# The norms between stages taken by halves of the tokens, with the blocks on either side of them

**Trace summary.** How to read it: one execution, slowest core, us unless ns; L and a number is a source line. 1 busy time by engine, 2 the same in 40 slices (tenths; PEclk the granted TensorE clock), 3 DMA queues, 4 the chain that set the end, 5 groups by cost and what they waited for, 6 DMA issues and landing times.

```text
span 3078.5 us, 33756 instructions
## 1 busy us (share of the span) xinstructions
PE 2826.4 (92%) x13053; PEld 2274.7 (74%) x13053; DVE 1421.9 (46%) x2742; ACT 1107.7 (36%) x2075; POOL 991.5 (32%) x669
## 2 busy tenths in 40 slices
PE   5999999599999999999979998678898999999998
PEld 4777877488787887888867755446686888888886
DVE  5444444446454464453544467979524211212224
ACT  5111112344344433443443557854524212122122
POOL 2222232354434344343422444231223323233231
PEclk7999999899999999999989998899999999999998
DMA  5332332322222222222221220000111111111111
GB/s 201 89 82 69 83 96 62 106 70 69 57 65 61 57 69 57 57 69 57 62 77 41 73 60 14 8 1 1 62 48 35 42 55 52 45 55 37 55 40 68
DMA packets 302777, 185.22 MB, mean 60 GB/s; under 512 B 11742, under 2 KB 296986, under 8 KB 301338
## 3 DMA queue, kind: packets, MB, share of 16 engines
q1 hardware_dynamic: 301466, 178.88, 19.9%
q10 hardware_dynamic: 1152, 4.19, 0.4%
HBM read 169.77 MB, written 13.28 MB: 59 GB/s over the span
## 4 chain that ended last, share of the span: by engine, by line
PE 76%; DVE 11%; issue 3%; POOL 3%; ACT 3%; DMA 2%; SPq 1%; DVEq 0%; POOLq 0%; ACTq 0%
PE psum L1289 64%; PE psum L1405 3%; PE psum L1354 2%; DVE top_t L1872 2%; DVE work_t L1874 2%; DMA w_raw_t<-in_conv_w_in 1%; POOL w_lo_t L2356 1%; PE psum L1383 1%; PE psum L1527 1%; DVE w_raw_t L1589 1%; PE psum L1422 1%; PE psum L1497 1%; PE psum L1344 1%; DVE w_raw_t L1586 1%; SPq L2455 1%
## 5 line engine op out<-in xcount | busy, mean ns | idle before, releaser
L1289 PE MATMUL psum<-h_hi_t,w_hi_t 128*128 128x512 f32 x2576 | 1048.6, 407 | 75.2 <-POOL w_lo_t L2356 47.9
L1289 PE MATMUL psum<-h_hi_t,w_lo_t 128*128 128x512 f32 x2576 | 1018.5, 395 | 0.0
L1289 PE MATMUL psum<-h_lo_t,w_hi_t 128*128 128x512 f32 x2576 | 1017.4, 395 | 0.0
L2356 POOL TENSOR_TENSOR w_lo_t<-w_raw_t,w_hi_t 128x1024 fp32r<-128x1024 f32 (+4 forms) x223 | 484.0, 2170 | 1639.2 <-ACT w_hi_t L2031 1639.2
L1289 PEld LDWEIGHTS psum<-h_hi_t,w_hi_t 128*128 128x128 f32 x2576 | 492.8, 191 | 189.0 <-issue 55.8
L1289 PEld LDWEIGHTS psum<-h_hi_t,w_lo_t 128*128 128x128 f32 x2576 | 491.7, 191 | 107.4
L1289 PEld LDWEIGHTS psum<-h_lo_t,w_hi_t 128*128 128x128 f32 x2576 | 492.8, 191 | 98.1 <-issue 0.5
L2031 ACT ACTIVATE w_hi_t<-w_raw_t 128x1024 fp32r<-128x1024 f32 (+4 forms) x223 | 211.5, 949 | 525.0 <-DMA w_raw_t<-in_conv_w_in 245.2
L1671 DVE SCALAR_TENSOR_TENSOR x_t<-psum,mod_t,x_t 128x512 f32<-128x512 f32 x128 | 95.9, 750 | 304.9 <-PE psum L1289 304.8
L2147 ACT ACTIVATE prob_t<-prob_t,stat_t 128x256 f32<-128x256 f32 (+2 forms) x192 | 88.2, 460 | 241.3 <-DVE stat_t L1753 241.3
L1718 DVE TENSOR_TENSOR rot_t<-psum,cos_t 128x512 f32<-128x512 f32 x96 | 66.1, 689 | 209.8 <-PE psum L1289 191.8
(11 more groups left out here) (260 smaller groups left out, 3904.3 us busy)
## 6 DMA issues: line engine op xcount, KB each, us to landing
w_raw_t<-in_dil_w_in SPq DMA_DIRECT2D x64, 512.0 KB, 4.3
w_raw_t<-in_ada_w SPq DMA_DIRECT2D x48, 512.0 KB, 5.6
w_raw_t<-in_f_w_in SPq DMA_DIRECT2D x44, 512.0 KB, 3.8
w_raw_t<-in_conv_w_in SPq DMA_DIRECT2D x32, 512.0 KB, 4.5
w_raw_t<-in_w_mod SPq DMA_DIRECT2D x32, 512.0 KB, 5.6
w_first_t<-in_w_mod SPq DMA_DIRECT2D x8, 1024.0 KB, 14.0
x_park<-x_t SPq DMA_DIRECT2D x2, 4096.0 KB, 12.0
x_t<-x_park SPq DMA_DIRECT2D x16, 512.0 KB, 6.1
```

The source lines that it names most:

```text
L1289: done = e.matmul(bank_of(room), wp[:, s, k, :], ap[:, k, half_of(h)], start=(k == 0 and i == 0), stop=(k == kt - 1 and i == 2))
L2356: e.tensor_tensor(w_lo[:, s, 0:kt, :], w_raw[:, n % RAW, 0:kt, :], w_hi[:, s, 0:kt, :].bitcast(F32), ALU.subtract).then_inc(*up("w_lo", n))
```

**Timings so far.**

| what | before |
|---|---|
| time, median of 3 runs | 3075.14 us (3074.67 to 3078.99) |
| profiled execution, its own time | 3080.3 us |
| its span | 3078.5 us |
| TensorE matmuls busy | 2826.4 us, 92% |
| VectorE, ScalarE, GpSimd busy | 1421.9, 1107.7, 991.5 us |
| mean granted clock of TensorE | 0.956 |
| DMA moved | 185.22 MB, mean 60 GB/s |

**Computes.**

```python
def rms_norm(x, g, eps):                                   # first block; rmsnorm in the second is the same
    return x * lax.rsqrt(jnp.mean(x * x, axis=-1, keepdims=True) + eps) * g

# first block, stage i of 2
mod = silu(c) @ w_mod[i] + b_mod[i]; shift, scale, gate = split(mod, 3)
h = rms_norm(x, norm_g[i]) * (1 + scale) + shift
x = x + gate * (short_conv_mixer, dilated_mixer)[i](h)     # each ends in  y @ w_out
x = rms_norm(x, final_g)
# second block
sh_m, sc_m, gt_m, sh_f, sc_f, gt_f = split(silu(c_2) @ ada_w + ada_b, 6)
x = x + gt_m * dsa_mixer(rmsnorm(x, g_mix) * (1 + sc_m) + sh_m)
x = x + gt_f * conv_ffn(rmsnorm(x, g_ffn) * (1 + sc_f) + sh_f)
return rmsnorm(x, g_final)
```

**Patch.** Last and first blocks of a stage are taken in pairs, ordered by halves. `last_pair` takes the last two blocks of a stage, both on the first half, then on the second, with the token sums and the spread of the first half between them; `first_pair` puts the norm of the first half ahead of the last eviction, and the first two blocks of the next stage on it ahead of those on the second half. At the end the gain is multiplied in on ScalarE (`x_g`), the tiles are turned unnormed, and the root is multiplied in where they are evicted. A square root on a constant stands ahead of each last pair. The table and mask loads of the dilated stage come ahead of the 4 MB copy of x, which waits for the last eviction in place of the norm; the third rope block comes ahead of the first modulation blocks; the look-ahead reaches one item further. The adds of squares and the diagonals are written with scalar_tensor_tensor in place of tensor_tensor.

```diff
@@ -263,9 +263,10 @@
         ropes = [Item(w_in, (G_RATES * n + g) * HEADS + hd) for g in range(G_RATES) for n in range(2)]
         mods = [Item(ada_w, 6 * hd + n, False) for n in range(2 * G_RATES)]
         if hd == 0:
-            items += ropes[:2] + mods[:2]
-        for n in range(2 if hd == 0 else 0, 2 * G_RATES):
-            items += [ropes[n], mods[n]]
+            items += ropes[:3] + mods[:2] + [ropes[3]] + mods[2:4] + [ropes[4], mods[4], ropes[5], mods[5]]
+        else:
+            for n in range(2 * G_RATES):
+                items += [ropes[n], mods[n]]
@@ -411,7 +412,7 @@
 
     def look_ahead(self):
         n = self.n_taken - 1
-        while self.n_split < min(n + 3, len(self.items)) and not any(
+        while self.n_split < min(n + 4, len(self.items)) and not any(
                 self.items[m].split for m in range(n + 1, self.n_split)):
@@ -484,6 +488,115 @@
                         make()
             self.look_ahead()
 
+
+
+    def load_all(self):
+        while self.load_next():
+            pass
+
+    def norm_sums(self, tag, h):
+        self.token_sums(tag, 0, h)
+        if tag == "dil":
+            self.token_sums(tag, 1, h, "second_sum")
+        self.add("root", tag, 0, h, D)
+        if tag == "dil":
+            self.add("second_root", tag, h)
+
+    def norm_spread(self, tag, h):
+        return self.spread(tag, 2 if tag == "dil" else 0, h, ("xn", tag, h, KD - 1))
+
+    def last_pair(self, ring, source, tag):
+
+
+        self.add("sqrt_ahead", tag)
+        blocks = [self.take_block() for _ in range(2)]
+        self.load_all()
+        kt, rooms, room = self.items[blocks[0]].kt, {}, None
+
+        def mul(j, h, k0, k1):
+            if k0 == 0:
+                rooms[j, h] = self.take(ring, *self.read_by("out", (tag, KD - 2 + j), h))
+            self.add("mul", blocks[j], h, k0, k1, rooms[j, h], source)
+
+        def out(j, h):
+            self.add("out", tag, KD - 2 + j, blocks[j], h, rooms[j, h])
+            self.after_product("out", (tag, KD - 2 + j), h)
+
+        for j in range(2):
+            mul(j, 0, 0, kt)
+        for j in range(2):
+            out(j, 0)
+        mul(0, 1, 0, 4)
+        self.norm_sums(tag, 0)
+        if kt > 4:
+            mul(0, 1, 4, kt)
+        self.slot_free[self.slot[blocks[0]]] = ("product", blocks[0], 1)
+        if tag == "ffn3":
+            out(0, 1)
+            mul(1, 1, 0, kt)
+            return blocks[1], rooms[1, 1], None
+        self.hand_on()
+        self.load_all()
+        if kt < KD:
+            mul(1, 1, 0, kt)
+            room = self.norm_spread(tag, 0)
+            out(0, 1)
+        else:
+            room = self.norm_spread(tag, 0)
+            out(0, 1)
+            mul(1, 1, 0, kt)
+        self.slot_free[self.slot[blocks[1]]] = ("product", blocks[1], 1)
+        return blocks[1], rooms[1, 1], room
+
+    def first_pair(self, ring, tag, left, gain_col, shift_col):
+
+        src, which, (n_out, room_out, room) = ("h", tag), 2 if tag == "dil" else 0, left
+
+        turns = [(0, 0, 4), (1, 0, 4), (0, 4, KD), (1, 4, KD)] if tag == "conv1" else [(0, 0, 5), (0, 5, KD), (1, 0, 2), (1, 2, KD)]
+        rooms = {}
+
+        def mul(h, j, k0, k1):
+            n = blocks[j]
+            if k0 == 0:
+                rooms[h, n] = self.take(ring, *self.first_read_by(tag, j, h))
+            self.add("mul", n, h, k0, k1, rooms[h, n], src)
+            if (h, j, k1) == (1, 0, KD):
+                self.slot_free[self.slot[n]] = ("product", n, 1)
+                self.hand_on()
+                self.load_all()
+
+        steps = self.norm_steps(tag, 0, gain_col, shift_col, which, room)
+        for step in steps[:5]:
+            step()
+        self.hand_on()
+        self.load_all()
+        blocks = [self.take_block() for _ in range(2)]
+        self.add("out", tag, KD - 1, n_out, 1, room_out)
+        steps[5]()
+        self.after_product("out", (tag, KD - 1), 1)
+        for step in steps[6:]:
+            step()
+        mul(0, *turns[0])
+        if tag == "conv1":
+            mul(0, *turns[1])
+            self.norm_sums(tag, 1)
+            mul(0, *turns[2])
+        else:
+            self.norm_sums(tag, 1)
+            mul(0, *turns[1])
+            mul(0, *turns[2])
+        room = self.norm_spread(tag, 1)
+        mul(0, *turns[3])
+        for step in self.norm_steps(tag, 1, gain_col, shift_col, which, room):
+            step()
+        for turn in turns:
+            mul(1, *turn)
+        return blocks, rooms
+
+    def first_read_by(self, tag, j, h):
+        role, key = {"conv1": ("rope", (0, j)), "dil": ("lat_c", (j,)), "lat": (("ffn_u", "ffn_v")[j], (0,))}[tag]
+        return self.read_by(role, key, h)
+
     def read_by(self, role, key, h):
 
...
@@ -495,6 +608,8 @@
             tag, d, squares = key[0], key[1], OUT_SQUARES.get(key[0], ())
             for which, scaled in enumerate(squares):
                 self.square(tag, which, h, d, scaled)
+            if tag == "ffn3":
+                self.add("x_g", d, h)
         if role == "lat_c":
...
-        rooms = [self.spread(tag, 0, h, ("xn", tag, h, KD - 1)) for h in range(NH)]
-        for h in range(NH):
-            self.norm_half(tag, h, gain_col, shift_col, 0, rooms[h])
+    def norm_steps(self, tag, h, gain_col, shift_col, which, room):
+
+        tiles = {}
+
+        def step(k):
+            if k < KD:
+                tiles[k], after = self.wide("h_lo_g" if k % 2 else "h_lo_v", tag, h, k)
+                self.add("norm_high", tag, h, k, gain_col, shift_col, which, room, tiles[k], after)
+            if k:
+                self.add("norm_low", tag, h, k - 1, shift_col, tiles[k - 1])
+
+        return [lambda k=k: step(k) for k in range(KD + 1)]
 
 
...
-        self.add("leave_conv")
-        self.hand_on()
-        wide_banks = self.all_rooms = self.ring([(b,) for b in range(8)])
-        self.modulated_norm("conv1", KD, 3 * KD)
-        while self.load_next():
-            pass
+        self.add("load_rope")
+        opened = self.first_pair(self.all_rooms, "conv1", self.left, KD, 3 * KD)
         self.add("enter_dilated")
         self.all_rooms = banks
...
-                    modulation(6 * KD)
-                    modulation(6 * KD + 1)
                     continue
                 for n in range(2):
+
+                    for c in (2 * g + n,) if hd else ((), (), (0, 1), (2, 3), (4,), (5,))[2 * g + n]:
+                        modulation(6 * KD + 6 * hd + c)
...
+        opened = self.first_pair(ring, "dil", self.left, 2 * KD, 6 * KD)
+        self.add("enter_latent")
+        self.evict_pair(opened[0], [("lat_c", (0,)), ("lat_c", (1,))], opened[1])
+        rooms = [self.spread("dil", 0, h, ("x_first", h, KD - 1)) for h in range(NH)]
         for h in range(NH):
             for k in range(KD):
-                self.add("first_norm", h, k, rooms_r[h])
-
-    def latent(self):
-        ring = self.all_rooms = self.ring([(b,) for b in range(8)])
-        src = ("h", "dil")
-        self.add("enter_latent")
-        while self.load_next():
...
             self.later(None, lambda h=h: sums(0, h))
         self.product(ring, src, "lat_k")
+        self.add("park_first")
...
     def end(self):
-        ring = self.all_rooms = self.ring([(b,) for b in range(8)])
-        self.add("enter_end")
-        for h in range(NH):
-            self.token_sums("ffn3", 0, h)
-            self.add("root", "ffn3", 0, h, D)
-            room = self.spread("ffn3", 0, h, ("x_last", h, KD - 1))
-            for k in range(KD):
-                self.add("last_norm", h, k, room)
-            for i in range(4 * h, 4 * h + 4):
-                for u in range(2):
-                    self.add("turn_out", i, u, self.take(ring, "o_rows_a" if u else "o_rows_v", i))
-                self.add("store", i)
+
+        ring, (n, room, _) = self.all_rooms, self.left
+
+        def turn(i, u):
+            self.add("turn_out", i, u, self.take(ring, "o_rows_a" if u else "o_rows_v", i))
+
+        self.add("out", "ffn3", KD - 1, n, 1, room)
+        self.after_product("out", ("ffn3", KD - 1), 1)
+        for i in range(3):
+            for u in range(2):
+                turn(i, u)
+            self.add("store", i)
+        self.norm_sums("ffn3", 1)
+        for i in range(3, NT):
+            for u in range(2):
+                turn(i, u)
+            self.add("store", i)
         self.add("finish")
 
...
-            if tag == "x":
-                return [("x_in", NT - 1, k // 4)]
-            return [("x_out", tag, k, h) for h in range(NH)]
+        def x_written(tag, k, h):
+
+            return ("x_in", NT - 1, k // 4) if tag == "x" else ("x_out", tag, k, h)
 
         def square_of(tag, which, h, k):
...
@@ -1607,8 +1703,8 @@
                         q.wait_ge(*at("square", tag, which, h, k))
                         if k > 1:
                             q.wait_ge(*at("sum_sq", tag, which, h, k - 1))
```

(120 more changed lines are left out.)

13 lines of the change are left out of this document (4 added, 9 removed).

**Outcome.** The kernel needs nearly the same time, 0.28% less.

| | before | after |
|---|---|---|
| time, median | 3074.9 us (6 runs, 3072.94 to 3078.99) | 3067.08 us (6 runs, 3061.46 to 3072.12) |
| ratio after / before | | 0.9972, 95% interval 0.9962 to 0.9983 |
| profiled execution, its own time | 3080.3 us | 3061.46 us |
| its span | 3078.5 us | 3059.7 us |
| mean granted clock of TensorE | 0.956 | 0.964 |

The kernel became faster by 7.8 us, 0.28%, where 56 us were forecast. In a second set of ten runs the changed kernel took 3065.53 us against 3077.72 us, a ratio of 0.9956 (0.9942 to 0.9970). The one profiled execution of before is slower than all six timed ones and that of after is the fastest of its six, so the spans lie 18.8 us apart and the medians 7.8. On the page after, TensorE is busy 2816.2 us in place of 2826.4, 92% of the span as before.

What follows compares the result with a forecast made beforehand. TensorE was taken to carry the kernel, block products being 64% of the chain. Savings of 19 (inner norms) + 20 (weight wait) + 17 (end) = 56 us gave 3019 us, 8 times in 10 within 3002 to 3040.

Steps and rivals of the forecast that it cites:

- Where the change acts: Whole kernel: the change can win only between TensorE's block products, which are 64% of the chain, at four norms between stages.
- At 541 some 8 us left of 13.8, at 1679 some 11 of 17.2, at 2307 some 7 of 13.6: together 19 saved: Three inner norms: time without products, partly filled by running one half's norm under the other half's products; 19 us saved.
- About 20 of the 23.5 us go: Weight wait behind the norm at 541: third rope block loaded and split ahead of x's park, about 20 us saved.
- The rival in the forecast: In-order queues delay evictions, raw buffers crowd: 0.5 us at each of 48 rope blocks, 40 more at norms; 3083 us, slower 0.03.
- The end, 17 us in place of 34: Tail after the last product: first three row tiles turn during the last squares; transposes 12.2 us, the rest some 5.
- The three-operand form of the adds is off the path: Adds written in three-operand form: claimed off the path, with no term in the sum.

**Why the prediction was wrong.**

The forecast was 3019 us, within 3002 to 3040; the kernel takes 3067.08. The main cause of the small gain: the new order saves 14.5 us at the end (measured alone, 3059.9 us against 3074.38) and 8.6 us at the convolution's norm (alone, 3065.78 us), and loses about as much as the end gains at the norm between the dilated and the latent stage. With that norm alone put back into the old order the kernel takes 3050.18 us, 15 to 17 less than the changed kernel's 3065.53 and 3067.08.

- **Where the change acts, right.** The forecast said that only the four norms between stages and the weight wait behind the first can pay. Nearly all of what both traces of the changed kernel share lies there or close behind.
- **"At 541 some 8 us left of 13.8, at 1679 some 11 of 17.2, at 2307 some 7 of 13.6: together 19 saved", the step that failed.** The three norms became longer by 1.7, 11.1 and 0.8 us (4.8, 11.3 and 1.3 in a second trace); set against that are 4.9 us won right behind the third. The forecast counted time without products as time that products of the other half can fill, at 0.227 us a matmul. Of the 44.6 us without products TensorE was idle for only 19.2 (6.6, 7.1 and 5.5 us in the windows from 541 to 560, 1679 to 1701 and 2307 to 2327); its other work, sums and spreads for the most part, was put at 3 to 5 us a norm and took 6.2, 8.9 and 5.6 us. So the 19 us needed nearly all of the idle time. Products did move in, but over the three norms only the other work became less, from 22.0 to 12.8 us. The idle time rose from 19.4 to 27.4 us, and the same 556 product matmuls took 147.5 us in place of 132.6. At 1679 none of them stood in the time of low clock before, and 24 do after, at 0.44 us each. The idle time is for the most part that of waits that the new order brought:
  - The last two blocks of a stage are needed together, and the second one's low part is late: TensorE waits 2.3, 1.7, 1.1 and 2.6 us for it in the four last pairs. With these splits cut to one k tile the kernel took 10.6 us less, with two of the waits gone, two down to 1.1 us, and less work on ScalarE and GpSimd besides.
  - Squares, adds, evictions and norm steps of two halves stand in one queue on each engine. At 1679 the second half's sums wait 1.9 and 0.7 us, and the 15 matmuls behind them take 6.14 us, 0.41 each in place of 0.23, with the granted clock at 0.55.
  - The residual's two diagonals now come behind the latent pair's squares and ahead of the next product. TensorE waits 4.4 us for them and runs its next 12 matmuls in 4.69 us. This one place is most of the loss: with the two spreads taken 18 matmuls earlier the kernel takes 3052.79 us, 13 to 14 less, and in the trace this norm costs 3.3 us more than before in place of 11.1. The forecast priced spreads as work of TensorE and gave the wait for these two nothing.
- **"About 20 of the 23.5 us go", right at the place and wrong in the sum.** The stretch is 24.2 us shorter, and the next 43 us of the kernel's own time give back 11.5: the pairs of modulation blocks on GpSimd hold the raw buffers, and TensorE waits 4.9 us for a low part, 3.2 for a modulation and 2.7 for the rotated keys. That is read from the chain of waits; no run took the pairs apart. The rival in the forecast named the raw buffers; it was the right mechanism at one place, and not at all 48 blocks, since the rest of the dilated stage adds only 1.6 us.
- **The end, 17 us in place of 34, right in size, in part by luck.** From the last product on it is 15.0 us. The turns take 7.1 us and not 12.2, at full clock, and the last pair takes 3.7 us more, for which the forecast had nothing: 2.6 of it is the late low part and 0.8 the sums. The two errors cancel in part. Net the end saves 15.2 us by the trace and 14.5 us timed alone.
- **A wait for a low part behind the norm at 2307, left out of the sum.** It was 3.3 us before and is gone, and the stretch is 4.9 us shorter. The longer look-ahead alone does not do it: in the kernel that had it, with the old norm at 2307, the wait is still 3.3 us and the stretch 1.3 us shorter.
- **"The three-operand form of the adds is off the path", open.** Their median is 0.693 us for 0.692 before, so the form costs nothing by its length. The adds themselves do stand on the chain of waits at 1679. No kernel was run with the old form alone.

The terms of the first trace sum to -18.8 us, 37 short of the 56 forecast: 28 of it at the inner norms (19 saved were forecast, 13.6 were lost in them and 4.9 won behind), 7 at the weight wait (12.7 for 20) and 2 at the end (15.2 for 17). The medians say -7.8 and -12.2; the traces are single executions, before's longer than all its timed runs and the first of after the fastest of six, and that difference is no step of the forecast. It goes in part with TensorE's granted clock: in the first set the changed kernel's times go from 3061.46 us at 0.964 to 3072.12 at 0.958.

**What to carry to other kernels.**

Before an ordering is changed to fill an engine's idle time, list for each new neighbour pair what the queues put between: which weight must be ready earlier than its buffer allows, and which small product has to pass behind another engine's evictions. A short product that waits on another engine (here two spreads of 0.9 us) costs its wait and then the clock behind it, so it belongs ahead of a block of products that is already fed. Idle time that is filled with products is worth their time at full clock only if the clock is full there: here 24 products at one norm took 10.6 us and not 5.5. And price a removed wait by what holds the next buffers, not by its own length: 24.2 us removed left 12.7.

**What the runs showed of the hardware.**

**A small VectorE operation beside GpSimd.** The two diagonals have one form and one size. By the timeline of the changed kernel, VectorE and then GpSimd (start us, us):

```profile
1710.99 3.43 DVE L1733 SCALAR_TENSOR_TENSOR norm_wide_t<-ident_t,factor_t 128x512 f32<-128x512 f32 x2
```
```profile
1711.38 2.50 POOL L2458 TENSOR_TENSOR w_lo_t<-w_raw_t,w_hi_t 128x1024 fp32r<-128x1024 f32 x1 [4.13 <-ACT w_hi_t L2123]
```

The first takes 0.684 us. The second, begun at 1711.6, takes 2.83 us and ends 0.55 us behind GpSimd's split at 1713.88. The three-operand form does not escape this: with it the longest add of squares is 2.474 us, with the plain form before it was 2.466, and both end 0.55 us behind a split on GpSimd. The Trainium skill, page "SBUF — State Buffer", section "Who interferes with whom", says that the port pair shared by VectorE and GpSimd is an exclusive lock, and that a VectorE instruction with two inputs in SBUF contends with a GpSimd instruction that reads SBUF. The trace agrees, with 2.83 us where 0.68 is usual.

**Short gaps and the clock.** In the changed kernel TensorE had little to do from 1679.3 to 1682.9 (gaps of 1.9 and 0.7 us, eight small sums between) and from 1709.06 to 1714.6 (gaps of 2.8 and 1.7 us, one spread between). Behind both, the granted clock is at its lower level, 1.2 GHz, for most of a stretch:

```profile
1684.30:1690.60 6.30, 6.30 (x17) 4.87 (x18) 2.71 (x7) 1.59 (x4) 1.28 (x1) 0.55 0.00 0
...
1716.60:1721.30 4.70, 4.70 (x16) 3.65 (x14) 4.70 (x8) 0.00 (x0) 0.00 (x0) 0.57 0.00 0
```

With the residual's two spreads taken 18 matmuls earlier the second pair of gaps is gone; the granted clock is 1.00 from 1705 to 1720, and TensorE is busy for all 15 us.
